# Experts of a mixture ranked by token count on chip, and computed one, two or four at a time

## The edit

The expert stage keeps its steps of 128 rows but cuts them in three ways. A program on VectorE ranks the experts by how many tokens they got. Experts 0 and 1 keep fixed places in the first step. Of the others, the two fullest (ranks 2 and 3) have a step of their own each, with 128 rows (kind D); the next 36, two to a step, 64 rows each (T); the last 24, four to a step, 32 rows each (Q). That is 19 T, 2 D and 6 Q steps, 27 a layer. The spare units are gone; a count above its rank's rows still starts the general path.

`key` is count x 64 minus the expert's number, so that it tells both. `rank_experts` sorts it with eight rounds of `max` and `match_replace` and gets the expert numbers as integers (`eint`). TensorE transposes keys and positions (`key_columns`), and multiplies them by a permutation (`into_ranks`), so that the columns of `onehot` and the row values stand in rank order. All steps are written out; there is no loop over steps any more. SP reads each expert's number from SBUF into a register. Load n goes to slot n % 4 and waits for the step that used load n - 4.

```diff
+STATIC, DOUBLE, QUAD = 2, 2, 24
+CAP = {"T": 64, "D": 128, "Q": 32}
+def plan():
+    rank = {"T": [0], "D": [STATIC], "Q": [NE - QUAD]}
+    n_of = {"T": 2, "D": 1, "Q": 4}
+    steps, n = [], 1
+    for i, kind in enumerate("TQTTTTTTQTDQTDQTTTTTTQTTTTQ"):
+        r = rank[kind][0]
+        steps += [(kind, r, n_of[kind], n)]
+        rank[kind][0] = r + n_of[kind] if i else STATIC + DOUBLE
+        n += n_of[kind]
+    return steps
...
 # SP
-                def load_pair(p, j, ids):
-                    sp.wait_ge(gu_done, l * NP + p - 1)
-                    for q in range(2):
-                        load_gate_up(2 * j + q, of("w_gate", l, ids[q]), of("w_up", l, ids[q]), gu_in[l][2 * j + q])
-                    sp.wait_ge(y_filled, 2 * (l * NP + p - 1))
-                    for q in range(2):
-                        load_down(2 * j + q, of("w_down", l, ids[q]), d_in[l][2 * j + q])
+                for s, (kind, r0, m, n0) in enumerate(STEPS):
+                    if s == 1:
+                        sp.wait_ge(id_ready, l + 1)
+                    ids = [r if r < STATIC else sp.value_load(eint[0:1, r:r + 1], min_val=0, max_val=NE - 1) for r in range(r0, r0 + m)]
+                    for q in range(m):
+                        n = n0 + q
+                        if n == U:
+                            sp.wait_ge(sh_gu, l + 1)
+                        elif n > U:
+                            sp.wait_ge(gu_done, l * NS + OWNER[n - U] + 1)
+                        load_gate_up(n % U, of("w_gate", l, ids[q]), of("w_up", l, ids[q]), gu_in[l][n % U])
+                    for q in range(m):
+                        n = n0 + q
+                        if n == U:
+                            sp.wait_ge(sh_y, l + 1)
+                        elif n > U:
+                            sp.wait_ge(y_filled, 2 * (l * NS + OWNER[n - U] + 1))
+                        load_down(n % U, of("w_down", l, ids[q]), d_in[l][n % U])
...
 # TensorE
+            def key_columns(l):
+                pe.wait_ge(key_ready, l + 1)
+                pe.transpose(GUB[l][0:NE, 256:384], key, ident)
+                for g in range(G):
+                    for a in range(2):
+                        mm = pe.transpose(ACC[l][0][0:NE, (2 * g + a) * P:(2 * g + a + 1) * P], sg[:, g, a, :], ident)
+                mm.then_inc(turned_done, 1)
+            def into_ranks(l):
+                pe.wait_ge(sT_ready, l + 1)
+                pe.wait_ge(perm_ready, l + 1)
+                for g in range(G):
+                    for a in range(2):
+                        mm = pe.matmul(GUB[l][:, (2 * g + a) * NE:(2 * g + a + 1) * NE], sT[:, g, a, :], perm, start=True, stop=True)
+                mm.then_inc(srt_done, 1)
...
-                    for c in range(KC):
-                        for q in range(2):
-                            mm = pe.matmul(gub[CAP * q:CAP * (q + 1), :], hg[:, j, c, CAP * q:CAP * (q + 1)],
-                                           gu_slot[2 * j + q][:, :, c, :], start=(c == 0), stop=(c == KC - 1))
+                    for c in range(KC):
+                        for q, r in enumerate(parts(m)):
+                            mm = pe.matmul(gub[r, :], hg[:, b, c, r], gu_slot[(n0 + q) % U][:, :, c, :], start=(c == 0), stop=(c == KC - 1))
...
 # VectorE
+            def rank_experts(l):
+                left_in = key
+                for r in range(NE // 8):
+                    best = ranked[:, 8 * r:8 * r + 8]
+                    link(dve.max(out=best, in_=left_in))
+                    if r < NE // 8 - 1:
+                        link(dve.match_replace(out=rest_of[:, r % 2, :], in_to_replace=best, in_values=left_in, imm_value=-BIG))
+                        left_in = rest_of[:, r % 2, :]
...
-                    for q in range(2):
-                        r = slice(CAP * q, CAP * (q + 1))
+                    m = STEPS[p][2]
+                    for q in range(m):
+                        r = slice(P // m * q, P // m * (q + 1))
...
                 add_out(l)
                 top8(l)
+                positions(l)
+                rank_experts(l)
                 tokens(l)
-                positions(l)
                 experts(l)
```

More of the change, by code:

```diff
@@ L974, in combine, with step @@
                     mm.then_inc(c_done, 1)
[L976 to L977 removed]
+                def step(p):
+                    b, last = p % 2, p == NS - 1
+                    gate_up(p, b)
                     if not last:
[L979 to L980 removed]
+                        gather(p + 1, 1 - b, 0)
+                    if p:
                         combine(p - 1, False)
[L982 removed]
+                    else:
                         pe.wait_ge(rk_ready, l + 1)
[L984 removed]
+                    turn(p, b, last)
                     if not last:
[L986 to L987 removed]
+                        gather(p + 1, 1 - b, 1)
+                    down(p)
                 pe.wait_ge(tok_ready, 4 * l + 4)
@@ L991, in experts @@
                 gather(0, 0, 1)
-                step(0, 0, 0, first=True)
-                step(1, 1, 0)
-                with pe.Fori(1, NP // V - 1) as i:
-                    for j in range(V):
-                        step(V * i + j, j, i)
-                step(NP - 3, 0, NP // V - 1)
-                step(NP - 2, 1, NP // V - 1)
-                step(NP - 1, 0, NP // V, last=True)
-                combine(NP - 1, True)
+                for p in range(NS):
+                    step(p)
+                combine(NS - 1, True)
                 pe.wait_ge(flag_ready, l + 1)
@@ L1650, in low_parts, with step @@
                     ins.then_inc(ysp_ready, 1)
-                def step(p, j, first=False, ahead=True, last=False):
-                    if not first:
+                def step(p):
+                    if p:
                         low_parts(p - 1)
@@ new lines, in overflow, with then @@
+                    cap, more = xn[:, 0, 128:192], xn[:, 0, 192:256]
+                    n = 0
+                    def then(ins):
+                        nonlocal n
+                        n += 1
+                        ins.then_inc(ov["step"], 1)
+                        dve.wait_ge(ov["step"], n)
+                    then(dve.tensor_scalar(cap, key, ranked[:, NE - QUAD - 1:NE - QUAD], 32.0, ALU.is_ge, ALU.mult))
+                    for last, op in ((STATIC + DOUBLE - 1, ALU.add), (STATIC - 1, ALU.subtract)):
+                        then(dve.tensor_scalar(more, key, ranked[:, last:last + 1], 64.0, ALU.is_ge, ALU.mult))
+                        then(dve.tensor_tensor(cap, cap, more, op))
@@ L1719, in overflow @@
+                    then(dve.tensor_tensor(rest, sg[:, :, 0, :], cap.unsqueeze(1).to_broadcast([P, G, NE]), ALU.subtract))
+                    then(dve.scalar_tensor_tensor(out=rest, in0=rest, scalar=32.0, in1=sg[:, :, 1, :], op0=ALU.is_gt, op1=ALU.mult))
                     with dve.Fori(0, NE) as e:
```

261 lines of the change are left out of this document (112 added, 149 removed).

## What the kernel has to compute

```python
def moe(x, w_router, router_bias, w_gate, w_up, w_down, ws_gate, ws_up, ws_down):
    scores = jax.nn.sigmoid((xt @ w_router).astype(jnp.float32))
    _, idx = lax.top_k(scores + router_bias.astype(jnp.float32), TOP_K)      # TOP_K = 8 of 64 experts
    gate = jnp.take_along_axis(scores, idx, axis=-1)
    gate = gate / jnp.sum(gate, axis=-1, keepdims=True) * ROUTE_SCALE        # 2.5
    ...
    # each expert e, on the rows of the tokens that picked it:
    hb = jax.nn.silu(xb @ w_gate[e]) * (xb @ w_up[e])                        # 1024 -> 256
    return hb @ w_down[e]                                                    # 256 -> 1024
    ...
    shared = (jax.nn.silu(xt @ ws_gate) * (xt @ ws_up)) @ ws_down
    return (routed + shared.astype(jnp.float32)).astype(x.dtype).reshape(shp)
```

## Where the time went without the edit

| | |
|---|---|
| median of three runs | 1698.09 us |
| the profiled execution | 1698.93 us, span 1697.1 us |
| TensorE matmul busy | 1582.8 us (93%) |
| VectorE, ScalarE busy | 650.6 us (38%), 362.1 us (21%) |
| mean granted TensorE clock | 0.968 of full speed |
| DMA | 524.04 MB, mean 309 GB/s |
| L941 (gate/up of experts) | 464.5 us busy, 2112 records |
| L963 (down of experts) | 241.1 us busy, 1056 records |

### Its profile

One profiled execution on the slowest core, in us unless ns is written; L12 is line 12 of the kernel. 1 busy time (PEld: TensorE's weight loads), 2 busy tenths in 40 slices (PEclk: granted clock), 3 DMA queues, 4 the chain that ended last, 5 costly groups with the idle time before them and its releaser, 6 DMA issues.

```text
span 1697.1 us, 23968 instructions
## 1 busy us (share of the span) xinstructions
PE 1582.8 (93%) x9431; PEld 773.0 (46%) x9431; DVE 650.6 (38%) x1388; ACT 362.1 (21%) x672; POOL 72.9 (4%) x118
## 2 busy tenths in 40 slices
PE   4999998999999999999699987899999999999993
PEld 1334556444444444444244454464444444444441
DVE  2124434433333433433456145244333333343333
ACT  2002322121222222212210323212122122222221
POOL 2200000000000000000111032000000000000000
PEclk9999999999999999999899998899999999999997
DMA  9886947899999999999555500089999999999970
GB/s 342 296 297 223 374 138 328 329 399 384 397 379 394 389 394 392 394 382 393 187 174 184 161 5 8 34 340 402 388 395 387 392 387 391 395 398 387 386 289 37
DMA packets 106317, 524.04 MB, mean 309 GB/s; under 512 B 8965, under 2 KB 10160, under 8 KB 54688
## 3 DMA queue, kind: packets, MB, share of 16 engines
q1 hardware_dynamic: 101392, 510.10, 76.6%
q0 software_dynamic: 4880, 13.33, 2.4%
HBM read 518.05 MB, written 2.23 MB: 307 GB/s over the span
## 4 chain that ended last, share of the span: by engine, by line
PE 91%; DVE 4%; DMA 2%; ACT 1%; issue 1%; DVEq 0%; SPq 0%; POOL 0%; ACTq 0%
PE bank L941 26%; PE bank L963 14%; PE bank L930 11%; PE bank L600 10%; PE bank L972 10%; PE bank L590 3%; PE bank L610 3%; PE bank L802 2%; PE bank L889 2%; DMA big<-in_w_ada_dram 2%; PE bank L613 1%; PE bank L820 1%; PE bank L950 1%; PE bank L741 1%; DMA big<-in_w_up_dram 1%
## 5 line engine op out<-in xcount | busy, mean ns | idle before, releaser
L941 PE MATMUL bank<-big 128*64 128x512 f32 x2112 | 464.5, 592 | 2.0 <-DMA big<-in_w_up_dram 1.1
L941 PEld LDWEIGHTS bank<-big 128*64 128x64 f32 x2112 | 152.4, 137 | 301.8 <-issue 301.8
L963 PE MATMUL bank<-big 128*64 128x512 f32 x1056 | 241.1, 598 | 1.0 <-DVE big L1631 1.0
L930 PEld LDWEIGHTS bank<-onehot,big 128*128 128x128 bf16 x3168 | 177.7, 98 | 53.1 <-issue 53.1
L930 PE MATMUL bank<-onehot,big 128*128 128x128 bf16 x3168 | 198.6, 219 | 0.0
L972 PE MATMUL bank<-big,back 128*128 128x512 bf16 x792 | 185.1, 384 | 6.1 <-DVE big L1649 6.1
L600 PE MATMUL bank<-big,hT 128*128 128x512 f32 (+1 forms) x416 | 176.4, 584 | 6.2 <-issue 5.3
L1212 ACT ACTIVATE big<-bank,sl 128x512 bf16<-128x512 f32 x132 | 90.7, 687 | 425.5 <-PE bank L963 425.5
L1643 DVE SCALAR_TENSOR_TENSOR xn<-bank,sl,big 128x512 f32<-128x512 f32 x132 | 99.0, 750 | 182.1 <-ACT big L1212 182.1
L1623 DVE TENSOR_TENSOR big<-big,bank 128x256 f32<-128x256 f32 x66 | 27.9, 422 | 278.3 <-ACT big L1206 278.3
L600 PEld LDWEIGHTS bank<-big,hT 128*128 128x128 f32 x416 | 79.8, 193 | 100.5 <-issue 97.7
(11 more groups left out here) (285 smaller groups left out, 1117.4 us busy)
## 6 DMA issues: line engine op xcount, KB each, us to landing
big<-in_w_gate_dram SPq DMA_DIRECT2D x132, 1024.0 KB, 8.9
big<-in_w_up_dram SPq DMA_DIRECT2D x132, 1024.0 KB, 11.1
big<-in_w_down_dram SPq DMA_DIRECT2D x132, 1024.0 KB, 8.9
big<-in_w_ada_dram SPq DMA_DIRECT2D x24, 2048.0 KB, 11.5
big<-in_w_in_rec_dram SPq DMA_DIRECT2D x8, 2048.0 KB, 10.8
big<-in_w_in_attn_dram SPq DMA_DIRECT2D x4, 2048.0 KB, 8.2
big<-in_w_out_attn_dram SPq DMA_DIRECT2D x2, 2048.0 KB, 11.4
big<-in_w_out_rec_dram SPq DMA_DIRECT2D x2, 2048.0 KB, 10.8
```

What stands on the lines that cost most here:

```text
L930: mm = pe.matmul(bk[:, i * P:(i + 1) * P], xb[:, n // 3, n % 3, c, :], onehot[:, b, n // 3].rearrange("p q s -> p (q s)"), start=(n == 0), ...
L941: mm = pe.matmul(gub[CAP * q:CAP * (q + 1), :], hg[:, j, c, CAP * q:CAP * (q + 1)], gu_slot[2 * j + q][:, :, c, :], start=(c == 0), stop=( ...
L963: mm = pe.matmul(yb[half][CAP * q:CAP * (q + 1), :], hsT[:, f, CAP * q:CAP * (q + 1)], d_slot[2 * j + q][:, f, half * 512:(half + 1) * 512 ...
```

## Timing with the edit

New time over old: 0.9543, so faster.

The changed kernel takes **1622.28 us** (median of 4 runs, 1618.43 to 1623.16) where the kernel before takes 1699.46 (4 runs): ratio 0.9543, 95% interval 0.953 to 0.9556, faster by 4.6%. The prediction was 1608, its range 1580 to 1648, case A's own 1592 to 1625.

The account below looks back on a forecast made before the run. TensorE was taken as the bound (91% of the span), DMA right behind. Per layer -96.6 + 35.1 + 15.3 + 0.8 = -45.4 us, two layers -90.8, from 1698.93 us: 1608 us, range 1580 to 1648.

Parts of the forecast that it names:

- case A: Whole kernel: the sum as it stands, stalls 3.2 to 4.6 us, half a clock term either way: 1592 to 1625 us; 52%.
- Fewer steps: Expert stage: 27 steps instead of 33 at 16.10 us each take 96.6 us off each layer.
- A quad costs TensorE what a T step does: Four-expert (Q) steps on TensorE: 64 narrow matmul records take what 32 wider ones took, added 0.
- case D: Q steps: narrow tiles run only two at a time, 10.5 us more per step: 1678, up to 1705 us; chance 4%.
- The stalls: Gate/up multiplies before and behind Q steps: nine waits for late loads, 3.9 us each, 35.1 us a layer, bounds 28.8 and 41.4.
- The clock: TensorE behind each of nine stalls: lowered clock loses 1.7 us each, 15.3 us a layer; bounds 0 and 3.4 each.
- Case C: TensorE behind the stalls: no clock loss, 1578 us, or 1565 with stalls of 3.2 us; chance 14%.
- SP and code: SP's written-out steps with register loads of expert numbers: added 0; without cover up to 4.8 us per Q step.
- Case E: TensorE's written-out steps: code supplied too slowly; slower from 2.3 us per added step, 1729 us at 5.3; chance 3%.
- Head: Ranking ahead of the expert stage: five new transposes +1.3 us, dropped spare-unit arithmetic -0.5, net +0.8 us a layer.
- case B: Expert stage: stalls of 4.6 us with 3.4 us of clock loss each, 1651 us, range 1625 to 1660; chance 23%.
- case F: Expert loads: DMA cannot feed the fewer steps, or the general slow path or unknowns: 1700 to 1740 us; 4% in all.

## Afterwards

### Why the prediction was right, and where it was off

*Fewer steps, -96.6 a layer:* right. With all loads short a stage is 418.4 us against 513.6 less 96.6 = 417.0.

*A quad costs TensorE what a T step does:* right. 64 narrow records take 7.07 us where nothing was waited for; case D (two at a time) fell.

*The stalls:* nine a layer, at the nine places named, the quads behind a D spared, down loads hidden: right. The size was off. "A stall of 3.2 to 4.6 us; I take 3.9" measured 4.27 in layer 0 and 4.53 in layer 1, single ones from 3.3 to 5.3. 38.4 and 40.8 us stood where the sum has 35.1. Two things make up the difference. The step "TensorE is ready after 9.23" fails for the first step of a stage, which has no combine of a step before it: TensorE is ready 7.6 us behind its multiply there, and the first stall is 1.6 us longer for it (5.34 and 5.05 us). And the multiply that waits started 12.5 to 14.4 us behind the end of the one ahead, on average 13.3 in layer 0 and 13.6 in layer 1 (0.14 us of it between landing and start), where the mean of the prediction's 12.4 and 13.8, from an idle queue, is 13.1. For four transfers the idle queue was nearly the right price.

*The clock, 15.3 a layer:* right in kind. Single multiplies lost 0 to 2.9 us, 1.4 the least of those that lost any; the kernel with extra matmuls shows that the idle wait causes it. That 16.5 and 17.0 lie so near 15.3 is in part luck: the stretch from first to last gate/up start holds eight of the nine multiplies, at 2.1 us each and not 1.7. The ninth lost 1.7 and 1.6 us behind it. It did not lengthen the rest of the span, because the last combine of each layer, from whose 4.45 us the prediction took its 1.7, took 2.76 in the changed kernel, after the same idle time:

```profile
794.51 2.76 PE L1013 MATMUL bank<-big,back 128*128 128x512 bf16 x12 [3.06 <-DVE big L1692]
```

Counted whole, the stalls cost 18.2 and 18.6 us of clock a layer, and 1.7 came back at the end of each. Case C fell.

*SP and code, 0:* right. (Case E's sum does not come out as it stands: 5.3 us for each of 40 steps, less 90.8, is 121 us over the kernel before, which is 1820 us and not 1729.) *Head, +0.8:* 1.4 and 0.2 us, within the scatter of that place.

Per layer the sum said -45.4. Measured were -96.6 + 38.4 + 16.5 + 1.4 (changes of kind) + 1.4 (head) = -38.9, and -96.6 + 40.8 + 17.0 + 1.4 + 0.2 = -37.2, together -76.1. Of the 14.7 us by which the sum was short, 9.0 are the stall term (3.3 + 5.7), 2.9 the clock, 2.8 the changes of kind. Both terms erred the same way, towards case B. Case A holds the result, 3 us under its upper end; B's own sum, 1651, and F do not.

One thing the prediction did not work out stands beside case F: by its own 2.53 us per transfer the loads need 460.5 us. For the stretch from first to last gate/up its sum is 513.6 - 96.6 + 35.1 + 15.3 = 467.4, only 7 us more, and 473.3 and 476.2 were measured at a DMA share of 0.96. So the floor did not decide this change, but by little, and it decides the next. It is why more quads gain nothing with loads in halves and why halves stop at 460; over a pair of steps it has its part in what denser quads lose. The Trainium skill's page "HBM Reference", section "Specifications (TRN2)", says that a core that streams alone measures about 425 GB/s. The 420 and 424 GB/s in the windows above agree; the 358 GB/s of the Trainium skill's page weighed in the prediction is again not what held here.

### What to carry to other kernels

Price a late transfer in the queue in which it will stand. For four whole transfers an idle queue gave nearly the right figure here (13.1 us for 13.3 and 13.6), but not where two and two short ones were left (7.5 for 10.3 to 11.7). Ask too whether the step ahead is a whole one: the first of a stage was not. Beside the sum of steps and stalls, work out the floor by bytes, for the stage and for the densest pair of steps: where the two lie near each other, the stage came out above both here (476.8 us for eight quads, where the changed kernel's 473.3 less two steps and plus four stalls of 6.2 is 465.9). Fewer, denser steps then only move the wait. If the waits come from buffers that are freed late, freeing them in halves, and only those, brought the stage to full DMA engines here.

### What was not expected of the hardware

The time lost to the clock behind a wait varies at equal idle time: a multiply behind 3.26 us idle took 7.08 us (step 8, layer 1), one behind 3.35 us took 9.92 (step 2, layer 0). With late loads short, 2.66 us idle cost nothing and 2.52 us cost 1.7 us; with eight quads, 3.61 us cost nothing (multiply at 532.87 us). The last combine of a layer lost 1.7 us in the kernel before and nothing in the changed kernel (both layers), each behind some 3.05 us idle. The first two of these in the timeline of the changed kernel:

```profile
1245.06 5.36 PE L981 MATMUL bank<-big 128*32 128x512 f32 x48 [3.26 <-DMA big<-in_w_up_dram]
```
```profile
343.41 9.92 PE L981 MATMUL bank<-big 128*64 128x512 f32 x32 [3.35 <-DMA big<-in_w_up_dram]
```

(The view of the first ends at 1250 us and cuts the multiply short.) What decides between them stays open.

Halves of 512 KB move a little less than whole loads: 405 GB/s over a stage where all gate/up loads are halves, 409 where only the late ones are, each with the DMA engines full; between them lie 6.2 us in layer 0 and 4.1 in layer 1. That the size alone does it was not tried apart.
